# Value projection of a two-layer attention encoder on eight cores: two product terms joined into one 512-column matmul, their halves added by VectorE

### What does this kernel compute?

```python
def layer_ab(x, norm_g, w_in, rel_bias, f_bias, w_out):
    h = rms_norm(x, norm_g)
    proj = h @ w_in
    qa, ka, va, qb, kb, vb, f_logit, gate = split_cols(proj, [...])
    log_f = jax.nn.log_sigmoid((f_logit + f_bias).astype(jnp.float32))
    ya = chunked_relbias_attention(heads(qa, 8), heads(ka, 8), heads(va, 8), rel_bias)
    yb = forgetting_attention(heads(qb, 8), heads(kb, 8), heads(vb, 8), log_f)
    y = jnp.concatenate([ya.reshape(b, s, W_A), yb.reshape(b, s, W_B)], axis=-1)
    y = y * jax.nn.silu(gate)
    return x + y @ w_out
...
def reference(x, ...):
    x = layer_ab(x, norm_0, w_in_0, rel_bias_0, f_bias_0, w_out_0)
    x = layer_c(x, norm_1, w_in_1, sinks_1, w_out_1)     # sliding-window attention, 16 heads
    return rms_norm(x, norm_f)
```

### What was edited?

The V groups of windows 1 to 3 that are not packed (five, eight and five groups: 18) take two matmuls per slice k in place of three: lo x hi with 256 columns, and hi times both weight parts side by side with 512 columns, whose right half (hi x lo) lies in columns 256 to 511 of the same PSUM bank. The 512-column one comes first at k = 0, to begin both halves. After the unchanged subtraction VectorE adds the scaled right half into V's lo part, behind a wait for its own first write. V groups of window 0, the packed V groups, and all K, Q, G, O groups stay as they are.

```diff
@@ -137,6 +137,11 @@
+def wide(gr):
+
+    return gr.what == "V" and gr.n >= 1 and not short(gr)
@@ -585,6 +590,7 @@
+        s_vlo = sem("first_part_of_values_lo_written")
@@ -694,6 +700,8 @@
+            if wide(gr):
+                return hT0[:, a, k, P * gr.i:P * gr.i + P], w[:, :, k, :] if b == BOTH else w[:, b, k, :]
@@ -714,7 +722,7 @@
-            terms = ((HI, HI), (HI, LO)) if packed(gr) else WIDE_TERMS if gr.what == "Q" else TERMS
+            terms = ((HI, HI), (HI, LO)) if packed(gr) else WIDE_TERMS if gr.what == "Q" or wide(gr) else TERMS
@@ -739,7 +747,7 @@
-                if gr.what == "Q" and k == gr.ks[0]:
+                if (gr.what == "Q" or wide(gr)) and k == gr.ks[0]:
                     a, b = terms[1 - m]
@@ -890,9 +898,16 @@
-                ins = nc.vector.scalar_tensor_tensor(V[kind][rows, t, :, LO, :], by_head(j[rows, 0:CB]),
+                low = V[kind][rows, t, :, LO, :]
+                ins = nc.vector.scalar_tensor_tensor(low, by_head(j[rows, 0:CB]),
                                                      rstd[rows, gr.i:gr.i + 1],
                                                      V[kind][rows, t, :, HI, :].bitcast(F32), ALU.mult, ALU.subtract)
+                if wide(gr):
+                    ins.then_inc(s_vlo, 1)
+                    dve.wait_ge(s_vlo, sum(wide(g) for g in GROUPS[:gr.g]) + 1)
+                    ins = nc.vector.scalar_tensor_tensor(low, by_head(j[rows, CB:2 * CB]),
+                                                         rstd[rows, gr.i:gr.i + 1],
+                                                         low.bitcast(F32), ALU.mult, ALU.add)
```

### Where does the old version spend its time?

How to read it: one execution, slowest core, us unless ns; L and a number is a source line. 1 busy time by engine, 2 the same in 40 slices (tenths; PEclk the granted TensorE clock), 3 DMA queues, 4 the chain that set the end, 5 groups by cost and what they waited for, 6 DMA issues and landing times.

```text
span 368.5 us, 6694 instructions; the slowest of 8 cores (363.1 to 368.5 us)
## 1 busy us (share of the span) xinstructions
PE 354.7 (96%) x2399; PEld 332.1 (90%) x2399; DVE 246.0 (67%) x665; ACT 228.3 (62%) x454; POOL 159.7 (43%) x131
## 2 busy tenths in 40 slices
PE   8799999999999999999999999999999999989992
PEld 6699988899999999999888989999988898989881
DVE  2898767747478456445463954756687898788865
ACT  2469794736476745442454547454877587999952
POOL 0003546510537718160005305652542629887990
PEclk9988899989999999999999999999889999889997
DMA  6999630612633053203140281233758429995301
GB/s 177 333 312 337 241 114 2 173 60 41 217 115 116 0 159 126 62 3 116 64 164 18 98 209 52 30 128 91 251 184 259 148 95 332 273 347 158 126 12 58
DMA packets 19985, 53.41 MB, mean 145 GB/s; under 512 B 5472, under 2 KB 7520, under 8 KB 19952
## 3 DMA queue, kind: packets, MB, share of 16 engines
q1 hardware_dynamic: 19808, 52.96, 45.5%
q10 hardware_dynamic: 144, 0.03, 0.1%
HBM read 51.64 MB, written 0.56 MB: 142 GB/s over the span
## 4 chain that ended last, share of the span: by engine, by line
PE 81%; DVE 6%; ACT 5%; DMA 5%; issue 2%; SPq 1%; DVEq 0%; ACTq 0%
PE J L748 57%; PE PV L1161 6%; PE T L1060 5%; PE S L1139 5%; DMA WVFRAW<-in_w_first 3%; DMA BIAS_B<-cum_forget 2%; PE T L748 2%; PE S L748 2%; ACT WR L643 1%; DVE L L1213 1%; PE PV L1175 1%; PE PV L748 1%; ACT LP L1441 1%; ACT PT L1065 1%; PE PV L1432 0%
## 5 line engine op out<-in xcount | busy, mean ns | idle before, releaser
L648 POOL TENSOR_TENSOR W<-WRAW,W 128x1024 fp32r<-128x1024 f32 x45 | 108.2, 2422 | 136.1 <-ACT W L643 135.7
L748 PE MATMUL J<-W,hT 128*128 128x256 f32 x744 | 99.0, 290 | 0.7 <-DVE SGF L914 0.3
L748 PE MATMUL J<-hT,W 128*128 128x512 f32 (+3 forms) x512 | 98.9, 349 | 0.0
L748 PEld LDWEIGHTS J<-W,hT 128*128 128x128 f32 x744 | 93.7, 197 | 1.4 <-DVE W L648 0.6
L748 PEld LDWEIGHTS J<-hT,W 128*128 128x128 f32 x512 | 85.5, 191 | 7.2
L643 ACT ACTIVATE W<-WRAW 128x1024 fp32r<-128x1024 f32 x48 | 49.2, 1053 | 3.4 <-DMA WRAW<-in_w_in 3.3
L1181 ACT ACTIVATE L<-L,negm 128x640 f32<-128x640 f32 (+2 forms) x24 | 23.3, 970 | 23.0 <-DVE negm L1213 23.0
L1065 ACT ACTIVATE PT<-T 128x512 fp32r<-128x512 f32 (+2 forms) x56 | 24.5, 484 | 18.6 <-PE T L1060 16.2
L1069 DVE TENSOR_TENSOR PT<-T,PT 128x512 fp32r<-128x512 f32 (+2 forms) x56 | 28.6, 547 | 3.7 <-ACT PT L1065 3.5
L648 POOL TENSOR_TENSOR WR<-WRRAW,WR 128x1024 fp32r<-128x1024 f32 x11 | 26.1, 2408 | 8.7 <-ACT WR L643 8.7
L1139 PE MATMUL S<-KX,QX 128*128 128x512 f32 (+2 forms) x96 | 24.3, 360 | 0.2 <-DVE negm L1213 0.2
(11 more groups left out here) (207 smaller groups left out, 592.9 us busy)
## 6 DMA issues: line engine op xcount, KB each, us to landing
WRAW<-in_w_in SPq DMA_DIRECT2D x48, 512.0 KB, 5.8
WRRAW<-in_w_out SPq DMA_DIRECT2D x16, 512.0 KB, 6.7
xt<-in_xt SPq DMA_DIRECT2D x8, 512.0 KB, 12.3
XN<-in_x_rows SPq DMA_DIRECT2D x8, 512.0 KB, 12.0
BIAS_B<-cum_forget SPq DMA_DIRECT2D x8, 512.0 KB, 6.5
HK<-in_ext_bias SPq DMA_DIRECT2D x8, 192.0 KB, 4.3
WVFRAW<-in_w_first SPq DMA_DIRECT2D x4, 264.0 KB, 9.9
X<-in_x_rows SPq DMA_DIRECT2D x2, 512.0 KB, 5.0
```

Of the source, the lines that this page charges most:

```text
L648: eng.tensor_tensor(parts[LO], raw, parts[HI].bitcast(F32), ALU.subtract)\
L748: mm = nc.tensor.matmul(products, lhsT, rhs, start=(m == 0), stop=(m == per - 1))
```

### How fast was the old version?

| what | value |
|---|---|
| median of the runs | 369.65 us (368.52 to 371.71) |
| the profiled execution's own time | 370.31 us |
| its span, on the slowest core | 368.5 us (363.1 to 368.5 us over the cores) |
| TensorE matmuls busy | 354.7 us, 96%, 2399 of them |
| TensorE weight loads busy | 332.1 us, 90% |
| VectorE busy | 246.0 us, 67% |
| ScalarE busy | 228.3 us, 62% |
| GpSimd busy | 159.7 us, 43% |
| chain that ended last | PE 81%, DVE 6%, ACT 5%, DMA 5%, issue 2% |

### What was predicted before the run?

The prediction took TensorE to bound the kernel where the change acts. A gain of 1.7 us from joined matmuls less 1.0 us of VectorE delays gave 0.7 us net, so 369.0 us, between 366.8 and 371.6 us.

### Faster or slower?

New time over old: 1.0088, so slower.

| | before | after |
|---|---|---|
| median of 15 runs | 369.65 us | 372.73 us |
| ratio of the times, 95% interval | | 1.0088 (1.0066 to 1.0111) |
| profiled execution's own time | 370.31 us | 371.98 us |
| spans of the cores | 363.1 to 368.5 us | 366.4 to 370.1 us |
| matmuls of the slowest core | 2399 | 2255 |

The change made the kernel 0.9% slower, some 3 us: within 1%, but above the forecast range of 366.8 to 371.6 us. The medians are of all 15 runs; two of the changed kernel's, 385.19 and 406.89 us, ran with cores of one die at a granted clock of 0.81 to 0.91 and are left out of the ratio.

A forecast was written before the change was run, and what follows sets the result against it.

The forecast's parts named there:

- TensorE bounds the stretch: Where the change acts, TensorE's matmuls are busy 19.00 of 19.00 and 27.49 of 28.00 us; only its steps or new waits matter.
- The gain, put at 12 ns a pair and 1.7 us: On TensorE, two narrow matmuls cost 242 ns, one wide 230; 144 joined pairs save 1.7 us, as columns stay.
- The price of one addition, 0.48 us plus a wait: VectorE gets 18 more 256-column additions from PSUM, 0.48 us each, some 8.6 us in all, plus a wait for its own write.
- No cost in window 2: VectorE is busy only 8.29 of 19.00 us in the second value window, so the additions fit there.
- Two or three delays, 1.0 us in sum: Around the third window TensorE already waits for VectorE, 0.33 and 0.17 us; items 0.5 us later there can show in full.
- The third bank gives the evacuation enough time: Claimed that the third PSUM bank leaves enough time for evacuation; no separate cost was put on it.
- The strongest way to the other side: Most of 18 additions reach TensorE through score rows and probabilities: 9 us less 1.7, 377 us; unlikely, over 1% slower 0.08.

### Why was the prediction wrong?

**What happened.** The change costs 3 us because VectorE's additions in windows 1 and 3 make it late and TensorE then waits for it. The change joins the hi x hi and hi x lo matmuls of 18 value groups into 512-column ones and gives VectorE the sum of the two halves. With the additions alone, TensorE's work left as it was, the kernel took 372.99 us (ratio 1.0097, 1.0072 to 1.0122) against 369.51 us for the kernel before timed beside it; with the joined matmuls and no addition it took 369.31 us (0.9998, 0.9967 to 1.0029). The changed kernel itself took 372.73 us, ratio 1.0088 (1.0066 to 1.0111).

**TensorE bounds the stretch: right.** On core 4 it had one idle moment above 0.15 us, of 0.3 us, over all the V, Q and K stages of windows 1 to 3 before, so every new wait moved the end. That is also why additions could cost so much: VectorE was busy 67% of the span, yet nothing on TensorE's side could take up its delays.

**The gain, put at 12 ns a pair and 1.7 us: right in kind, too large.** The dense stretch of window 2 shows 9.5 ns a pair (7.43 us for 60 matmuls, 7.24 us for the 40 that replace them), which would be 1.4 us for 144 pairs. With the addition left out, the stretch from the first V group of window 1 to the end became only 0.95 us shorter on its quickest core. Two things took most of the rest. Where half a V group stands between attention steps, its four pairs saved 0.02 to 0.03 us together (1.51 to 1.49 us and 1.42 to 1.39 us from its start to the next step), 5 to 8 ns a pair. And in window 3, where TensorE already waited for VectorE, it only came earlier to the wait: 0.1 us was gained there for 40 pairs. Joining saves no columns, only what is lost between two matmuls. The Trainium skill (TensorE: Matmul & The Clock Gate, Back-to-back issue gap) puts the isolated step of a warm matmul at its columns over 2.4 GHz plus about 2.5 ns; by that the estimate for 144 pairs would be 0.4 us. The trace shows more here, 9.5 ns a pair in the dense stretch.

**The price of one addition, 0.48 us plus a wait: right.** VectorE on core 4 shows it, first before the change, then after it:
```profile
99.95 0.48 DVE L893 SCALAR_TENSOR_TENSOR VA<-J,rstd,VA 128x256 fp32r<-128x256 f32 x1
100.35 0.68 DVE L1213 CUSTOM_DVE_ANT_0 L<-S,BIAS_B 128x512 f32<-128x512 f32 x1
```
```profile
100.52 0.47 DVE L902 SCALAR_TENSOR_TENSOR VA<-J,rstd,VA 128x256 fp32r<-128x256 f32 x1
101.03 0.48 DVE L908 SCALAR_TENSOR_TENSOR VA<-J,rstd,VA 128x256 fp32r<-128x256 f32 x1
101.43 0.68 DVE L1228 CUSTOM_DVE_ANT_0 L<-S,BIAS_B 128x512 f32<-128x512 f32 x1
```
From the old instruction to what follows it is 0.91 us, and it was 0.40 us before (99.95 to 100.35 us), so one addition puts VectorE back by 0.51 us. Between instructions with no wait the step is 0.40 us, behind the wait for its own write 0.51 us. The Trainium skill (VectorE: DVE Perf Modes, Rules for kernel authors) advises to keep down the count of chained operations, not of semaphores; here the operation is 0.40 us of the price, which agrees, and the wait adds 0.11 us.

**No cost in window 2: right.** Before the change VectorE was busy 30.91 of 64.80 us there (core 4), 48%, against 17.29 of 25.60 us, 68%, in the Q and K stage of window 1. With the change in that window alone, eight of the 18 groups, the stage went from 64.75 to 64.26 us, no new wait of TensorE came up, and the kernel took 368.24 us (0.9985, 0.9960 to 1.0010).

**Two or three delays, 1.0 us in sum: this is the step that failed.** With nothing but the additions, windows 1 and 3 became 3.9 us longer: 1.0 us in the V stage of window 1, 1.1 in its Q and K stage, 1.9 in window 3. Ten additions stand there, 5.1 us of VectorE at 0.51 each, so the loss is three quarters of what they take. Some 0.4 us of the 1.9 seem not to be their own time: a score step of VectorE began 0.35 us late in the kernels with all 18 additions and not with the change in windows 1 and 3 alone, where window 3 took 73.27 us in place of the changed kernel's 73.65; why, stays open. The prediction's 1.0 us was a count of the places where TensorE already waited, and waits that are already there do not show the places where it is about to. Window 1 had none and lost 2.1 us. What does show them is VectorE's own timeline. Before the change, on core 4, these were its only idle moments above 0.15 us between 99.95 and 115.03 us:
```profile
109.54 0.42 DVE L1233 TENSOR_REDUCE ysum<-PV 128x128 f32<-128x256 f32 x1 [0.39 <-PE PV L1161]
...
110.46 1.29 DVE L1069 TENSOR_TENSOR PT<-T,PT 128x512 fp32r<-128x512 f32 x2 [0.43 <-ACT PT L1065]
```
These are 0.8 us of idle time in 15 us, and three additions, 1.5 us, were put into it. After the change, in the same place, the first idle moment was gone and the second had grown:
```profile
111.17 0.41 DVE L1248 TENSOR_REDUCE ysum<-PV 128x128 f32<-128x256 f32 x1
...
112.59 1.29 DVE L1084 TENSOR_TENSOR PT<-T,PT 128x512 fp32r<-128x512 f32 x2 [0.93 <-ACT PT L1080]
```
It had grown because ScalarE, whose result VectorE needs in that step, was itself held up by VectorE's query operations; its timeline before and after:
```profile
108.12 1.68 ACT L856 ACTIVATE QX<-J 64x128 fp32r<-64x128 f32 x6 [0.98 <-DVE J L773]
```
```profile
110.25 1.69 ACT L864 ACTIVATE QX<-J 64x128 fp32r<-64x128 f32 x6 [2.52 <-DVE J L781]
```
So the idle time that VectorE had was no room for the additions: the 0.39 us used up in the first moment came back as 0.50 us more in the second, which is a wait for an engine that itself waits for VectorE. The whole stretch took VectorE 15.1 us before (99.95 to 115.03) and 16.65 after (100.52 to 117.17), 1.6 us more.

**"The third bank gives the evacuation enough time": wrong.** Three PSUM banks take the product groups in turn, and the prediction held that VectorE would empty each in time. The two longest new waits, 0.80 us each, were for a bank. VectorE finished the query parts of the first Q group (L925, two in the line) at 115.25 us (114.66 and 0.59), and TensorE began the second K group, which takes its bank, then:
```profile
114.66 0.59 DVE L925 TENSOR_TENSOR QX<-J,QX 64x128 fp32r<-64x128 f32 x2
```
```profile
115.31 0.92 PE L756 MATMUL J<-hT,W 128*128 128x352 f32 x4 [0.80 <-DVE QX L925]
```
In window 3 the third V group waited in the same way for the addition of the first, whose bank it takes (a gate group stands between them):
```profile
221.17 0.48 DVE L908 SCALAR_TENSOR_TENSOR VA<-J,rstd,VA 128x256 fp32r<-128x256 f32 x1
```
```profile
221.71 3.09 PE L756 MATMUL J<-W,hT 128*128 128x512 f32 x16 [0.80 <-DVE VA L908]
```
Before, the V operation of that place had ended at 219.24 us, 0.06 us before TensorE went on at 219.30: a bank released just in time looks like no wait at all.
```profile
218.76 0.48 DVE L893 SCALAR_TENSOR_TENSOR VA<-J,rstd,VA 128x256 fp32r<-128x256 f32 x1
```
```profile
219.30 3.13 PE L748 MATMUL J<-W,hT 128*128 128x256 f32 x24
```

**The strongest way to the other side**, most of the 18 additions passed on to TensorE for 377 us, was the right mechanism at the wrong size. The delays of windows 1 and 3 were passed on for the most part, those of window 2 were not. The prediction called it unlikely because the old trace showed only two small waits, 0.33 and 0.17 us, and these say nothing of waits that are about to come.

### What carries over to other kernels?

Before work is given to an engine that is not the bottleneck, look at its idle time inside each stretch that gets the work, line by line, and at how long before its use each buffer is released; its share of the span, and the bottleneck's present waits, say nothing of either. A trade of columns that stay for matmuls that go is worth only the gap between two matmuls, here under 10 ns each, and one operation of 0.5 us that is passed on from the other side undoes 50 of them. Here the same change gained 0.5 us in one window and cost 1.7 and 1.8 us in the others, so such a change is best tried stage by stage.

### What was not expected of the hardware?

A slice of one 256-column and one 512-column matmul was 9.5 ns shorter than one of three 256-column matmuls (7.24 against 7.43 us for 20 slices), where dense stretches of either width had promised 12 ns, and where the joined matmuls stood four pairs at a time between other work, it was 5 to 8 ns. And VectorE's wait for its own last write cost 0.11 us (0.51 against 0.40 us from start to start), so 18 of them are 2.0 us of its time. One step of VectorE began 0.35 us later with the same releaser at the same relative time, in the two kernels with all 18 additions alone; no run shows why.
